# Keys and values of the first forgetting pair projected in the first stage and stored in DRAM; that pair's last queries and gates in the first latent unit

**Profile.** How to read it: one execution, slowest core, us unless ns; L and a number is a source line. 1 busy time by engine, 2 the same in 40 slices (tenths; PEclk the granted TensorE clock), 3 DMA queues, 4 the chain that set the end, 5 groups by cost and what they waited for, 6 DMA issues and landing times.

```text
span 1942.8 us, 36357 instructions; the slowest of 8 cores (1918.7 to 1942.8 us)
## 1 busy us (share of the span) xinstructions
PE 1826.6 (94%) x11351; PEld 955.1 (49%) x11351; DVE 923.3 (48%) x1555; ACT 1288.6 (66%) x1564; POOL 564.8 (29%) x1188
## 2 busy tenths in 40 slices
PE   4777999999999999999999999999999999999998
PEld 3553544454555545554554455545454544444443
DVE  6676335644544464446445644464454433211127
ACT  4776566767776787678777877786777777511123
POOL 6884112221322132222222222222132222102432
PEclk9798888999999999999999999999999999999999
DMA  7632001100110011001101010110010013156327
GB/s 196 163 101 53 10 7 29 18 11 7 34 20 9 7 31 20 9 9 29 20 9 29 13 17 10 30 19 11 7 33 11 9 48 85 27 131 109 51 71 247
DMA packets 61754, 85.08 MB, mean 44 GB/s; under 512 B 25592, under 2 KB 39360, under 8 KB 61376
## 3 DMA queue, kind: packets, MB, share of 16 engines
q1 hardware_dynamic: 46672, 59.32, 10.2%
q0 software_dynamic: 14896, 23.43, 8.2%
HBM read 85.21 MB, written 17.99 MB: 53 GB/s over the span
## 4 chain that ended last, share of the span: by engine, by line
PE 77%; DVE 7%; ACT 6%; issue 5%; POOL 3%; DMA 1%; ACTq 0%; SPq 0%; DVEq 0%; POOLq 0%
PE ST L677 20%; PE OP L701 19%; PE PJ L621 6%; PE PJ L616 6%; PE PJ L595 5%; ACT PTR L868 5%; PE PJ L625 3%; DVE REGM L901 3%; PE PJ L744 2%; PE ST L750 2%; PE OP L750 2%; PE ST L744 2%; PE ST L765 1%; PE PJ L609 1%; DMA REGF<-xl 1%
## 5 line engine op out<-in xcount | busy, mean ns | idle before, releaser
L868 ACT ACTIVATE PTR<-ST 128x1024 bf16<-128x1024 f32 (+1 forms) x1152 | 1101.7, 982 | 385.1 <-PE ST L677 328.4
L901 DVE CAST REGF<-PJ 64x512 bf16<-64x512 f32 (+3 forms) x280 | 180.4, 644 | 393.4 <-PE PJ L616 177.4
L677 PE MATMUL ST<-REGM 128*128 128x512 bf16 (+3 forms) x1280 | 336.4, 353 | 13.9 <-ACT PTR L868 12.8
L701 PE MATMUL OP<-PTR,REGF 128*128 128x512 bf16 (+3 forms) x1280 | 332.1, 349 | 13.4 <-DVE SM L1065 7.9
L677 PE MATMUL ST<-REGF 68*128 68x512 bf16 (+3 forms) x1280 | 332.9, 349 | 11.8 <-ACT PTR L868 10.8
L701 PE MATMUL OP<-PTR,REGM 128*128 128x512 bf16 (+3 forms) x1280 | 336.9, 354 | 2.3 <-DVE SM L1065 0.9
L1339 POOL TENSOR_SCALAR_AFFINE_SELECT PTR<-PTR 128x128 bf16<-128x128 bf16 (+1 forms) x256 | 91.0, 355 | 456.4 <-ACT PTR L868 447.5
L701 PEld LDWEIGHTS OP<-PTR,REGF 128*128 128x128 bf16 x1280 | 113.4, 97 | 137.8 <-issue 32.2
L701 PEld LDWEIGHTS OP<-PTR,REGM 128*128 128x128 bf16 x1280 | 116.4, 99 | 124.9 <-issue 24.6
L901 DVE CAST REGM<-PJ 64x512 bf16<-64x512 f32 (+5 forms) x253 | 161.9, 643 | 26.2 <-PE PJ L609 12.3
L677 PEld LDWEIGHTS ST<-REGF 68*128 68x128 bf16 x1280 | 109.7, 98 | 128.2 <-issue 53.4
(11 more groups left out here) (207 smaller groups left out, 1839.9 us busy)
## 6 DMA issues: line engine op xcount, KB each, us to landing
REGF<-xl SPq DMA_DIRECT2D x43, 512.0 KB, 5.6
WT<-w_grp POOLq DMA_DIRECT2D x56, 256.0 KB, 6.4
og_rows<-SM SPq DMA_DIRECT2D x64, 128.0 KB, 1.7
out<-REGF SPq DMA_DIRECT2D x26, 256.0 KB, 3.0
REGM<-og_rows SPq DMA_DIRECT2D x8, 512.0 KB, 8.7
REGF<-og_rows SPq DMA_DIRECT2D x8, 512.0 KB, 15.4
REGM<-xl SPq DMA_DIRECT2D x6, 512.0 KB, 7.1
WT<-w_bra POOLq DMA_DIRECT2D x8, 256.0 KB, 5.6
```

The costliest lines, as they stand in the source:

```text
L677: t = te.matmul(ST[s][:, bank, at:at + n], lhsT=key_block(G, blk)[0:rows, :], rhs=query_tile(G)[0:rows, G.M * 512 + off:(G.M + 1) * 512], ...
L701: t = te.matmul(OP[G.slot_o][:, off:512], lhsT=value_block(G, blk), rhs=PT[G.n % 4][:, c0:c0 + n], start=(G.first and j == 0), stop=False)
L868: ae.activation(out=PT[it.n % 4][:, 0:group_cols(it)], in_=ST[it.n % 2][:, :, :].rearrange("p a b -> p (a b)")[:, 0:group_cols(it)], func= ...
L901: ve.tensor_copy(out=out, in_=in_).then_inc(*dve_done.up(*event))
```

**Old kernel.**

| | us |
|---|---|
| median of 3 runs (1925.6 to 1926.03) | 1925.8 |
| the profiled execution | 1943.78 |
| span of its slowest core, core 1 | 1942.8 |
| spans of its other cores | 1918.7 to 1942.0 |
| busy in that span: TensorE, ScalarE, VectorE, GpSimd | 1826.6, 1288.6, 923.3, 564.8 |

**Task.**

```python
u = rmsnorm(h, pre_norm_g[l])
proj = u @ w_in[l]
(cq, ckv, k_pe_raw, z_mla, fq, fk, fv, f_logit, z_fox, gate_a, gate_b) = jnp.split(proj, split_idx, axis=-1)
q = (rmsnorm(cq, mla_q_norm_g[l]) @ w_uq[l])...
kv = (rmsnorm(ckv, mla_kv_norm_g[l]) @ w_ukv[l])...
o_mla = causal_block_attention(q_m, k_m, v_mla, MLA_SCALE)        # latent branch, with rotary parts
y_mla = (o_mla * jax.nn.silu(z_mla)) @ w_br_mla[l]
log_f = jax.nn.log_sigmoid((f_logit + fox_forget_b[l]).astype(jnp.float32)).transpose(0, 2, 1)
cum = jnp.cumsum(log_f, axis=-1)
o_fox = causal_block_attention(fox_heads(fq), fox_heads(fk), fox_heads(fv), FOX_SCALE, cum)
y_fox = (o_fox * jax.nn.silu(z_fox)) @ w_br_fox[l]
mixed = (jax.nn.sigmoid(gate_a) * y_mla + jax.nn.sigmoid(gate_b) * y_fox) @ w_out[l]
h = h + rmsnorm(mixed, post_norm_g[l])
```

**Patch.** The keys and values of the first forgetting pair are no longer projected between the groups of the first two units. In the first stage, turns 8, 12, ..., 36 and 38 project the keys of four blocks each (the last: of one), and the turn behind each the values, through bank `PJX[2]`. ScalarE copies the keys, VectorE the values, to staging tiles; the DMA queue of SyncE stores them in two DRAM arrays and loads them into the forgetting pair's tiles: the first 25 blocks at the end of the first stage, the others behind the last step of the cumulative gates. The weights for it (512 KB each) are loaded in turn 2. There is one turn more, the input has 4 buffers in place of 5, and the early projections use `PJX[3]` (`PJX[2]` for the second half of the queries). The first pair's class 3 queries and gate go from the forgetting unit to the latent unit before it. GpSimd copies the 32-token head rows of the keys in four steps behind the cumulative gates. The core of the diff:

```diff
 RUNS = [(4 * r, min(4, NB - 4 * r)) for r in range(9)]
-TURNS = NB + 7
+TURNS = NB + 8
 NORM, TURN, TURNED, LATENT, SUMMED, SCALED, LTURN, LTURNED = 1, 2, 2, 3, 3, 4, 5, 6
+FOX_K_TURN = {4 * r + 8 if r < 8 else 38: r for r in range(9)}
+FOX_V_TURN = {4 * r + 9 if r < 8 else 39: r for r in range(9)}
 kps_turn = {b0 + n + 5: r for r, (b0, n) in enumerate(RUNS)}
...
         for _ in range(2 if kind == "q" and mla else 1):
             if early:
-                uses.append((count["u"], 2 + count["early"] % 2))
-                count["early"] += 1
+                uses.append((count["u"], 2 if uses else 3))
             else:
                 uses.append((count["u"], count["b"] % 2))
...
                 items += [("cum", k) for k in range(CUM_STEPS)]
-            for c in range(3):
-                items += of_class(False, pair, c, "kv")
+            if pair:
+                for c in range(3):
+                    items += of_class(False, pair, c, "kv")
             for c in range(3):
                 items += of_class(False, pair, c, "qz")
+            if not pair:
+                items += of_class(False, 0, 3, "qz")
             if 0 < pair < 7:
                 for c in (2, 1):
                     items += of_class(True, pair + 1, c, "q")
         else:
             if pair == 7:
                 items.append(("branch_weights", 0))
-            items += of_class(False, pair, 3, "kvqz")
+            if pair:
+                items += of_class(False, pair, 3, "kvqz")
             if pair < 7:
...
 
-    xs = [view(REGF, 4096 * i, [128, 1024], F32) for i in range(5)]
+    xs = [view(REGF, 4096 * i, [128, 1024], F32) for i in range(4)]
+    WPK = view(REGF, 16384, [128, 8, 128], BF16)
+    WPV = view(REGF, 18432, [128, 8, 128], BF16)
+    KST = [view(PTR, 2048 + 1024 * i, [128, 512], BF16) for i in range(2)]
+    VST = [view(PTR, 4096, [128, 4, 192], BF16), VXF]
+    KST8, VST8 = view(SM, 5696, [128, 128], BF16), view(SM, 5952, [128, 1, 192], BF16)
     xn = [view(REGF, 20480 + 2048 * i, [128, 1024], BF16) for i in range(2)]
     gpre_b = view(REGF, 24576, [128, 1024], F32)
...
                 te.transpose(out=tp[0:32 * n, 512:640], in_=KPB[r % 2][:, 0:32 * n], identity=ident_bf[:, :]).then_inc(*pe_done.up(("kps", r)))
+            if i in FOX_K_TURN:
+                r = FOX_K_TURN[i]
+                n = 512 if r < 8 else 128
+                qt.wait_ge(wp_in["k"], "all")
+                if 2 in freed:
+                    qt.wait_ge(*freed[2])
+                for c in range(8):
+                    t = te.matmul(PJX[2][:, 0:n], lhsT=WPK[:, c, :], rhs=uT[:, c, 512 * r:512 * r + n], start=(c == 0), stop=(c == 7))
+                t.then_inc(*pe_done.up(("fk", r)))
+            if i in FOX_V_TURN:
+                r = FOX_V_TURN[i]
+                qt.wait_ge(wp_in["v"], "all")
+                qt.wait_ge(act_done, ("fk", r))
+                for j in range(4 if r < 8 else 1):
+                    for c in range(8):
+                        t = te.matmul(PJX[2][:, j * 128:(j + 1) * 128], lhsT=uT[:, c, (4 * r + j) * 128:(4 * r + j + 1) * 128], rhs=WPV[:, c, :], start=(c == 0), stop=(c == 7))
+                t.then_inc(*pe_done.up(("fv", r)))
+                freed[2] = (dve_done, ("fv", r))
             if i in early:
...
             qt.wait_ge(bias_in, G.pair)
+        if not G.mla and not G.pair:
+            for part in range(2 if G.M == 3 else 1):
...
             if i < NB:
-                qa.wait_ge(x_in[i % 5], i)
+                qa.wait_ge(x_in[i % 4], i)
                 if i >= 1:
                     qa.wait_ge(act_done, ("sq", i - 1))
                 if i >= SUMMED + 1:
...
             if i == 13:
                 qa.wait_ge(pe_done, "cs")
-                ae.activation(out=CSXN, in_=PJX[2], func=AF.Copy, scale=-1.0).then_inc(*act_done.up("cs0"))
-                scalar_copy(CSX, PJX[2], "cs")
+                ae.activation(out=CSXN, in_=PJX[3], func=AF.Copy, scale=-1.0).then_inc(*act_done.up("cs0"))
+                scalar_copy(CSX, PJX[3], "cs")
+            if i - 1 in FOX_K_TURN:
+                r = FOX_K_TURN[i - 1]
+                n = 512 if r < 8 else 128
+                qa.wait_ge(pe_done, ("fk", r))
+                if r < 2:
+                    qa.wait_ge(dve_done, ("angle", 10))
+                elif r < 8:
+                    qa.wait_ge(fk_saved[r % 2], r - 2)
+                scalar_copy(key_stage(r)[0][:, 0:n], PJX[2][:, 0:n], ("fk", r))
             if i - 1 in early:
                 scalar_proj(early[i - 1])
...
                     qa.wait_ge(values_done, it.n - 4)
+                if it.n == 1:
+                    qa.wait_ge(fk_saved[0], 6)
+                    qa.wait_ge(fk_saved[1], 7)
+                if it.n == 2:
+                    qa.wait_ge(fv_saved[0], 6)
...
                 vector_copy(KPS[r % 2][0:32 * n, :], OP[(i - LTURNED) % 2][:, :].bitcast(BF16)[0:32 * n, 512:640], ("kps", r))
+
+    def vector_fox_values(r):
+        n = 4 if r < 8 else 1
+        qv.wait_ge(pe_done, ("fv", r))
+        if r < 2 or r == 8:
+            qv.wait_ge(pool_done, ("staged_ones", r))
+        else:
+            qv.wait_ge(fv_saved[r % 2], r - 2)
+        pv = PJX[2].rearrange("p (b k v) -> p b k v", b=4, v=64)
+        vector_copy(value_stage(r)[0].rearrange("p b (k v) -> p b k v", v=64)[:, 0:n, 0:3:2, :], pv[:, 0:n, :, :], ("fv", r))
 
...
+            if i == 5:
                 pool_latent_weights(0)
                 pool_gate_weights(0)
+            if i == 7:
...
                 qg.wait_ge(dve_done, "sums")
+                qg.wait_ge(fk_in[0], "all")
+                qg.wait_ge(fk_in[1], "all")
                 if pool_last:
                     qg.wait_ge(pool_done, pool_last[-1])
-                pool_last.append("vones_f")
-                pool_ones(VF, 25, NB - 1, "vones_f")
+                for M in range(4):
+                    pool_fox_heads(M)
+                pool_last.append(("kx", False, 0, 3))
             elif what == "latent_weights":
...
                 se.dma_start(out=later_qd, in_=LATER_Q[0:8, :]).then_inc(*later_saved.up("q", 16))
+            if i - 6 in FOX_K_TURN:
+                r = FOX_K_TURN[i - 6]
+                n = 512 if r < 8 else 128
+                qs.wait_ge(act_done, ("fk", r))
+                se.dma_start(out=fkd[:, 512 * r:512 * r + n], in_=key_stage(r)[0][:, 0:n]).then_inc(*key_stage(r)[1].up(r, 16))
+            if i - 6 in FOX_V_TURN:
+                r = FOX_V_TURN[i - 6]
+                n = 4 if r < 8 else 1
+                qs.wait_ge(dve_done, ("fv", r))
+                se.dma_start(out=fvd[:, 4 * r:4 * r + n, :], in_=value_stage(r)[0][:, 0:n, :]).then_inc(*value_stage(r)[1].up(r, 16))
             if i - 7 in early and early[i - 7].kind == "v":
...
                         sync_rotary_rows(0 if r == 5 else 1)
+        sync_fox_back(0)
+
+    def sync_fox_back(part):
+        for r in (6, 7, 8):
+            qs.wait_ge(key_stage(r)[1], r)
+            qs.wait_ge(value_stage(r)[1], r)
+        c0, c1, b0, b1 = ((0, 3200, 0, 25), (3200, TK, 25, NB - 1))[part]
+        if part == 0:
+            qs.wait_ge(dve_done, ("xn", NB - 1))
+            qs.wait_ge(pe_done, ("fv", 8))
+        for h in range(2):
+            se.dma_start(out=KF[h][0:64, c0:c1], in_=fkd[64 * h:64 * h + 64, c0:c1]).then_inc(*fk_in[part].up("all" if h else 0, 16))
+        se.dma_start(out=VF[:, b0:b1, :], in_=fvd[:, b0:b1, :]).then_inc(*fv_in[part].up("all", 16))
+        for M in (range(3), (3,))[part]:
+            for mm in range(4):
+                se.dma_start(out=VXF[32 * mm:32 * mm + 32, M, :], in_=fvd[0:32, 8 * M + 2 + 2 * mm, :]).then_inc(*vx_in[False, M].up((0, "all" if mm == 3 else mm), 16))
 
     def sync_rotary_rows(k):
...
                 if k == CUM_STEPS - 5:
+                    for j in range(2):
+                        qs.wait_ge(tk_saved[j], "all")
+                    qs.wait_ge(dve_done, "sums")
+                    sync_fox_back(1)
                     sync_bias_rows(0)
```

More of the change, by code:

```diff
@@ L144, in attention_plan @@
     plan = []
-    count = {"n": 0, "o": 0, "u": 0, "b": 0, "early": 0}
+    count = {"n": 0, "o": 0, "u": 0, "b": 0}
     th = [None]
@@ L306, in build_program @@
     later_kd = dram("later_k_rows", [8, 128], BF16, "Internal")
+    fkd = dram("fox_key_rows", [128, T], BF16, "Internal")
+    fvd = dram("fox_value_rows", [128, NB, 192], BF16, "Internal")
     kpd = dram("kpe_rows", [NB, 32, 128], BF16, "Internal")
@@ L436, in build_program @@
     wl_in = signal("wl_in")
-    x_in = [signal("x_in%d" % i) for i in range(5)]
+    x_in = [signal("x_in%d" % i) for i in range(4)]
+    wp_in = {k: signal("wp_in_" + k) for k in "kv"}
+    fk_saved = [signal("fox_key_rows_saved%d" % i) for i in range(3)]
+    fv_saved = [signal("fox_value_rows_saved%d" % i) for i in range(3)]
+    fk_in = [signal("fox_keys_in%d" % i) for i in range(2)]
+    fv_in = [signal("fox_values_in%d" % i) for i in range(2)]
     wms_in = signal("wms_in")
```

(72 more changed lines are left out.)

**Effect.** About level: a run takes 0.36% less time than it did.

The changed kernel takes 1918.6 us (median) against 1925.8 us: a ratio of 0.9964, 95% interval 0.9953 to 0.9975, so 6.9 us less by the ratio. The forecast was 1915 us.

What follows compares the result with a forecast made beforehand. It took engine hand-overs to bound the first stage and TensorE the first latent unit. First stage +27 us, units -37 us, reads back nothing: -10 us, so about 1915 us, 1898 to 1932 us eight times in ten.

Steps and rivals of the forecast that it cites:

- The way to 1935 us: Strongest opposite case: first stage grows by the whole 40 us plus some 8 us of input waits; slower had chance 0.21.
- The reads back cost nothing: Reads back before the first forgetting unit have most of a latent unit to land, so they cost 0 us.
- 37 us come back: First two units: taking out the first forgetting pair's key and value matmuls really returns about 37 us.
- The 40.6 us: First two units: 20.1 us of key and 20.5 us of value matmuls, taken as time of a full TensorE.
- The few microseconds that ScalarE's exponentials were to take back: First two units: a little of the 40.6 us is lost to exponentials nearing the limit, leaving about 37 us.
- The first stage grows by 27 us: First stage, up to about 150 us: the added matmuls and their side costs lengthen it by about 27 us.
- the overrun of the added matmuls: First stage: each of 16 full turns grows by 2.2 - 1.0 = 1.2 us, about 19 us.
- The other 8 us: First stage: one more turn 3 us; projection collisions, extra megabyte of weights and one input buffer fewer about 5 us.
- The queries and gates only move: First two units: queries and gates only move from one unit to the one before; no time was counted for it.

**Why the forecast came out near, with its terms wrong.**

The main cause of the measured outcome, in three terms: taking the key and value matmuls out of the first two units is worth some 28 us (an estimate from a run that left seven eighths of them out and gained 24.3 us), the longer first stage costs 7.6 us, and a wait that the change put ahead of GpSimd's masks costs 13.7 us. At that wait GpSimd stands until the value rows stored in DRAM are loaded back, before it writes ones into the first value block; its masks, for which TensorE waits, come behind it. With that wait alone moved the kernel took 1905.2 us (0.9893 of the time before), against 1918.6 us with the change as it is and 1925.8 us before. These terms give -28 + 7.6 + 13.7 = -6.7 us; measured were -6.9 us.

- The forecast of about 10 us less: the direction held, and 1918.6 us lies in the range of 1898 to 1932 us. Two terms were off, by 19 and by 9 us, and one of 13.7 us was missing; they nearly cancelled, so that the time came out near is luck. The way to 1935 us that was named, a first stage longer by all of the moved matmuls and by input waits (40 + 8 - 37 us give 1937 us), did not come.
- "The reads back cost nothing": this step failed. The prediction asked when the forgetting unit needs the rows, some 100 us later, and not which engine waits for them, and what stands behind that wait in its order. On core 4 GpSimd waited 19.05 us for a 9.62 us reload, as the reload was issued 9.3 us into the wait, and TensorE 11.59 us for the mask behind it; the latent unit kept its length, 116.8 us, although 240 of its 689 weight loads had gone. With the wait moved behind the cumulative gates it took 102.3 us. Whether an earlier place of the reload on SyncE's queue would do as well was not tried.
- "37 us come back": mis-sized. The 40.6 us were read on core 1 at a granted clock of 0.81. On core 4, at 0.96 to 0.98, the two units' value and key matmuls took 34.4 us:

```profile
L621 PE MATMUL PJ<-WT,uT 128*128 128x128 bf16 x264 | 17.7, 219 | 0.0
L616 PE MATMUL PJ<-uT,WT 128*128 128x512 bf16 (+2 forms) x71 | 16.7, 356 | 0.0
```

  Such rows overlap: all rows of TensorE in these two units sum to 250.3 us there, while the engine was busy for 102.9 + 87.7 = 190.6 us. So a row's busy time is more than its removal returns. With seven eighths of these matmuls left out of the kernel before, TensorE was busy for 22.9 us less in them and the kernel took 24.3 us less, so about 28 us for all (an estimate). The few microseconds that ScalarE's exponentials were to take back did not show: in the latent unit TensorE waited for them 5.1 us before and 5.3 us with the matmuls left out.

- "The first stage grows by 27 us": mis-sized, it grew by 7.6 us (10.4 us on core 4). Of the 27 us, 19 were the overrun of the added matmuls, 1.2 us in each of 16 turns, worked out from such rows at the clock of before. With seven eighths of these matmuls left out the stage was only 2.1 us shorter (152.9 against 155.0 us), at a clock of 0.91 to 0.95 in place of 0.96 to 1.00. The other 8 us, for one more turn, the collisions, the weights and the buffer less, were nearer: with an eighth of the matmuls the stage was still 5.5 us longer than before, so most of the growth is not matmul time. On core 4 the rows of the added matmuls are 16.2 + 15.0 us, but TensorE's busy time in the stage rose by 21.3 us, from 84.8 to 106.1 us, and its idle time fell from 60.9 to 50.0 us. Part of the difference is overlap, and part is the clock, 0.99 in place of 0.93: the rows of the older matmuls fell from 99.9 to 93.2 us.
- Most of the growth lies behind the last block. From the last weight load of its transposition to the first exponential the eight cores took 12.6 to 13.1 us before, 18.0 to 18.9 us with the change, and 16.7 to 17.8 us with seven eighths of the added matmuls left out. On core 4 of the kernel before, from the last block's transposition (line 530) to the first scores (line 677):

```profile
132.71 0.61 PE L530 MATMUL ST<-ident_bf,REGF 128*128 128x128 bf16 x8
...
143.75 0.61 PE L677 MATMUL ST<-REGM 128*128 128x512 bf16 x2
```

and on core 4 of the changed kernel:

```profile
137.72 0.61 PE L553 MATMUL ST<-ident_bf,REGF 128*128 128x128 bf16 x8
...
144.52 1.89 PE L600 MATMUL ST<-uT,REGF 128*128 128x512 bf16 x8 [1.61 <-DVE REGM L1110]
...
151.77 0.62 PE L600 MATMUL ST<-uT,REGF 128*128 128x128 bf16 x8
152.91 0.61 PE L608 MATMUL ST<-REGF,uT 128*128 128x128 bf16 x8 [0.52 <-ACT SM L829]
154.38 0.38 PE L721 MATMUL ST<-REGM 128*128 128x512 bf16 x1 [0.87 <-DVE SM L962]
```

11.0 us became 16.7 us: the last keys and values stand one behind another with copies between them, and little else is left to run beside them. Whether the rest comes from the buffer less, the extra weights or the copies was not tried.

- "The queries and gates only move": about right. Put back into the forgetting unit, those of class 3 made the forgetting unit 4.5 us longer and the latent one 3.1 us shorter, and the time did not tell the difference (ratio to the kernel before 0.9992, 0.9961 to 1.0022, against 0.9964 with the change as it is).

On the clock the Trainium skill says, in "TensorE: Matmul & The Clock Gate", Part 1: "the default state is throttled, and activity releases the throttle." The trace agrees: on core 4 a pair of score matmuls took 0.59 us ahead of the 11.59 us wait, at a granted clock of 0.97 (from 162 to 165 us), and a pair of value matmuls 1.01 us right behind it, at 0.50, the 1.2 GHz level after the 2.4 GHz one. It stayed at 0.50 to 182 us, and from 182 to 190 us it was 0.96, after TensorE had been busy for 5.1 of 5.4 us.

**What to carry to other kernels.**

When a result is sent through DRAM, look for each engine that waits for its return and for what stands behind that wait in the engine's fixed order; the place of the wait counts, not the time at which the data are used. Put the wait where the data are needed: here one 0.40 us instruction behind a reload cost 13.7 us. Compare the clocks of the cores before a duration is read from one of them, and don't take the busy time of a group of matmuls for what its removal returns, since groups overlap. A stage of hand-overs can take more matmuls than its turn-by-turn sum says; what it paid for here was mostly the longer chain of steps behind its last block.

**What the runs showed of the hardware.**

More TensorE work in the gaps of the first stage raised the granted clock, from 0.88 to 0.94 on the eight cores before to 0.96 to 1.00 with the change; with one of eight of the added matmuls it was 0.91 to 0.95. Some of the added time was paid back in shorter matmuls that were there already: on core 4 their rows in the stage sum to 99.9 us before and 93.2 us after.

In one execution of the kernel before, cores 0, 1, 6 and 7 were granted 0.80 to 0.81 in the first latent unit and cores 2 to 5, two on each die, 0.94 to 0.96; that unit then took 131 to 132 us on the former and 117 to 119 us on the latter. From the second latent unit on all eight cores were granted 1.00, with TensorE busy for 97% of the time. What set the difference was not found.
